# Half-size loads for the early expert weights, and the unit of four experts moved to second place

## The edit

`used` now releases the two slots of a block loaded whole at their own steps, the first after the even step and the second after the odd one. `blocks` loads in halves, all first halves ahead of all second ones, for the `w1` blocks of unit 1, the first `w1` blocks of unit 2 and the second `w2` blocks of unit 0. The unit of four experts with ranks 20 to 23 moves from third to second place.

```diff
     def used(self, key, part):
 
         for one in self.weights[key][1]:
-            if one.part == part or (one.part is None and part == 1):
-                for i in one.slots:
-                    self.spent_at[i] = self.n
+            if one.part == part:
+                self.spent_at[one.slots[0]] = self.n
+            elif one.part is None:
+                self.spent_at[one.slots[part]] = self.n
...
-        MAIN_UNITS = [(0, 2, 0, 64), (5, 2, 0, 64), (20, 4, 0, 32), (2, 1, 0, 128), (7, 2, 0, 64), (24, 4, 0, 32), (3, 1, 0, 128),
+        MAIN_UNITS = [(0, 2, 0, 64), (20, 4, 0, 32), (5, 2, 0, 64), (2, 1, 0, 128), (7, 2, 0, 64), (24, 4, 0, 32), (3, 1, 0, 128),
                       (9, 2, 0, 64), (28, 4, 0, 32), (4, 1, 0, 128), (11, 2, 0, 64), (13, 2, 0, 64), (15, 2, 0, 64), (17, 3, 0, 32)]
...
+        EARLY = [(1, 0), (1, 2), (1, 4), (1, 6), (2, 0)]
...
-                        p.blocks(keys, srcs, [None if fixed else r0 + n for n in range(lanes)], homes)
+                        p.blocks(keys, srcs, [None if fixed else r0 + n for n in range(lanes)], homes, x.first and (i, k) in EARLY)
...
-                            p.blocks(keys, srcs, [None if fixed else r0 + n for n in range(lanes)], [p.home() for n in range(lanes)], x.first and i == LAST and k == 4)
+                            p.blocks(keys, srcs, [None if fixed else r0 + n for n in range(lanes)], [p.home() for n in range(lanes)], x.first and i in (0, LAST) and k == 4)
```

## The program it belongs to

```python
def moe(h, router_w, router_b, w1, b1, w2, b2):       # h: 256 x 1024
    logits = h @ router_w + router_b                  # 32 experts
    top_v, top_i = lax.top_k(logits, 4)
    gates = softmax(top_v)
    ...                                               # sort (token, expert) pairs by expert
    def expert_block(xb, e):                          # w1[e]: 1024 x 2048, w2[e]: 1024 x 1024
        hid = xb @ w1[e] + b1[e]
        return clamped_swiglu(hid[:, :1024], hid[:, 1024:]) @ w2[e] + b2[e]
    ...
    return segment_sum(ys[dest] * gate, tok_sorted)
```

## Baseline

| what | value |
|---|---|
| time, median of 3 runs | 1820.24 us (1819.69 to 1823.36) |
| span of the profiled execution | 1818.1 us |
| TensorE busy | 1654.9 us (91%) |
| bytes moved | 546.95 MB, 301 GB/s over the span |
| share of the chain that ended last | PE 64%, DMA 20% |
| DMA by stretch of 6 us, from 252 to 318 us | 411, 46, 0, 309, 429, 434, 433, 411, 111, 164, 434 GB/s |
| gather, gates, scatter of one unit in the chain | 3.97, 0.34, 0.45 and 3.56 us |
| flip of one unit | 0.95 to 1.17 us |

### Profiler output for the unedited kernel

The page is one execution under the profiler, slowest core; times in us unless marked ns, Lnnn a source line. Parts: engine busy times, 40 slices in busy tenths (PEclk is TensorE's granted clock), DMA queues, the critical chain, the costliest instruction groups (busy, mean ns, idle before and its releaser), DMA issues.

```text
span 1818.1 us, 19674 instructions
## 1 busy us (share of the span) xinstructions
PE 1654.9 (91%) x8178; PEld 1004.8 (55%) x8178; DVE 480.2 (26%) x1012; ACT 263.0 (14%) x554; POOL 145.7 (8%) x277
## 2 busy tenths in 40 slices
PE   5999999949997699948899996899999999999997
PEld 2644674414343154413344442377778888888886
DVE  5656421202121102202111220245576212211101
ACT  2114321101011011101011110023213100200000
POOL 6673000000000000000000000010002000000000
PEclk8999999979998799978999998999999999999998
DMA  9567478999999999999999999963452344534340
GB/s 375 204 234 263 168 306 349 428 419 424 425 426 428 426 428 424 424 428 427 421 427 426 427 427 427 419 242 120 158 180 99 134 144 162 209 118 160 139 162 24
DMA packets 93916, 546.95 MB, mean 301 GB/s; under 512 B 6539, under 2 KB 18455, under 8 KB 62844
## 3 DMA queue, kind: packets, MB, share of 16 engines
q1 hardware_dynamic: 88960, 529.82, 72.0%
q0 software_dynamic: 4128, 14.42, 2.2%
q10 hardware_dynamic: 732, 1.38, 0.2%
HBM read 540.33 MB, written 7.62 MB: 301 GB/s over the span
## 4 chain that ended last, share of the span: by engine, by line
PE 64%; DMA 20%; DVE 1%; SPq 1%; issue 0%; ACT 0%; DVEq 0%
PE PS L1408 16%; DMA arena<-in_w 11%; DMA ring<-in_w 9%; PE PS L2368 8%; PE PS L1433 8%; PE PS L2202 4%; PE PS L2394 4%; PE PS L2215 3%; PE PS L2223 3%; PE PS L1384 2%; PE PS L1444 2%; PE PS L2209 2%; PE PS L1418 2%; PE PS L2358 2%; PE PS L2231 2%; PE PS L2249 1%
## 5 line engine op out<-in xcount | busy, mean ns | idle before, releaser
L1408 PE MATMUL PS<-arena 128*64 128x512 f32 (+2 forms) x984 | 271.2, 651 | 60.1 <-DMA ring<-in_w 39.7
L1408 PE MATMUL PS<-ring,arena 128*64 128x512 f32 (+2 forms) x928 | 220.7, 636 | 41.8 <-DMA arena<-in_w 29.0
L1408 PEld LDWEIGHTS PS<-arena 128*64 128x64 f32 (+2 forms) x984 | 84.1, 139 | 201.1 <-issue 200.5
L1433 PE MATMUL PS<-ring,arena 128*64 128x512 f32 (+2 forms) x576 | 143.2, 628 | 11.4 <-DMA ring<-in_w 7.2
L2368 PE MATMUL PS<-arena,ring 128*128 128x256 f32 x704 | 152.5, 379 | 0.0
L1680 DVE TENSOR_SCALAR arena<-PS 128x512 f32<-128x512 f32 x28 | 19.4, 691 | 501.7 <-PE PS L1418 501.7
L1408 PEld LDWEIGHTS PS<-ring,arena 128*64 128x64 f32 (+2 forms) x928 | 67.1, 134 | 152.0 <-issue 151.5
L2368 PEld LDWEIGHTS PS<-arena,ring 128*128 128x128 f32 x704 | 133.6, 190 | 18.1
L1433 PE MATMUL PS<-arena 128*32 128x512 f32 (+2 forms) x392 | 96.1, 619 | 8.7 <-DMA ring<-in_w 5.0
L1433 PEld LDWEIGHTS PS<-ring,arena 128*64 128x64 f32 (+2 forms) x576 | 46.4, 138 | 88.1 <-issue 88.1
L2202 PE MATMUL PS<-arena,ring 128*128 128x256 f32 x384 | 85.0, 380 | 0.7 <-DVE arena L2673 0.7
(11 more groups left out here) (479 smaller groups left out, 2051.5 us busy)
## 6 DMA issues: line engine op xcount, KB each, us to landing
ring<-in_w SPq DMA_DIRECT2D x92, 2048.0 KB, 22.1
arena<-in_w SPq DMA_DIRECT2D x74, 2048.0 KB, 22.9
ring<-in_w_ada SPq DMA_DIRECT2D x24, 1024.0 KB, 8.6
arena<-in_w SPq DMA_DIRECT2D x24, 1024.0 KB, 20.2
cst<-in_w SPq DMA_DIRECT2D x24, 1024.0 KB, 20.7
ring<-in_w_in SPq DMA_DIRECT2D x22, 1024.0 KB, 13.7
ring<-in_w_up SPq DMA_DIRECT2D x20, 1024.0 KB, 8.7
ring<-in_w_gate SPq DMA_DIRECT2D x16, 1024.0 KB, 7.0
```

The lines of the kernel that those rows point to most:

```text
L1408: m = pe.matmul(bank(("up", i, b))[rows[n], :], xs[:, k, rows[n]], tiles[n][:, b * 512:(b + 1) * 512], start=k == 0, stop=False, skip_grou ...
L1433: m = pe.matmul(bank(("down", i, c))[rows[n], :], actT[:, k, rows[n]], tiles[n][:, a:a + 512], start=k == 0, stop=k == 7, skip_group_check ...
```

## Timing with the edit

New time over old: 1.0039, so close to no change.

The changed kernel takes 1826.66 us (median of 7 runs, 1825.47 to 1829.86). The kernel before takes 1820.71 us beside it. The ratio is 1.0039, with a 95% interval of 1.0029 to 1.0048: slower by 0.39%, about 7 us by the ratio and 6 us by the medians. One of the seven runs of the kernel before took 3795.16 us and is left out of the ratio. The profiled spans are 1824.4 us and 1818.1 us.

What follows compares the result with a forecast made beforehand. The prediction took the weight stream as the bound from 310 to 1180 us. An early loss of 1.4 us plus a late stall of 3 us made 4.4 us, rounded down for slack: 1824 us, range 1817 to 1830.

Steps and rivals of the forecast that it cites:

- bound by the weight stream: From 310 to 1180 us the queue carries 425 GB/s, so only filling or opening holes in the stream changes the time.
- The early part: Ahead of 310 us: only 10 halves placed before a home freed at 304.3 us is needed; 1.4 us behind at 309.7 us.
- the early halves gain nothing: Second unit's first halves start about 5 us early, after step 0, but by 309.7 us the stream is 1.4 us behind.
- The late stall: At the one-expert unit, TensorE needs about 54 us a unit against 39 then 49 us of weights: 0 to 5 us, likeliest 3.
- the sum: Early loss plus late stall over the whole kernel: 1.4 + 3 = 4.4 us slower, rounded down for unseen slack.
- The faster side: Late stall absent and halves closing some 5 us of the early hole: about 1815 us; chance 0.2 of over 0.2% faster.

## Afterwards

### Why the prediction was right, and which term was too small

**What bounds the kernel.** The prediction said that the expert stage is bound by the weight stream, so that only holes in it count (a hole is a stretch in which the queue has nothing that it may load; a unit is one to four experts that are computed side by side). This held. The changed kernel has 7.8 us more of holes (30.8 against 23.0 us), and is slower by a ratio of 1.0039, which is 7 us. In the six variants the time followed the holes of the one profiled execution only to within 4 us (with the order alone changed there are 12 us more of holes than in the kernel before, and about 8 us were lost), so they say where the time goes, and the timed runs how much.

**The main cause.** The kernel is slower because the new order of units opens a hole in the weight stream at 580 us, 5.3 us long, that the kernel before doesn't have. The queue loads a unit's up weights (`w1`) beside the down weights (`w2`) of the unit before it. A load of 2 MB takes 4.9 us at 425 GB/s; an expert has four of them for `w1` and two for `w2`. In the new order the one-expert unit comes with the down weights of only two experts, 8 loads or 39 us, and the unit of two behind it with those of one expert, 10 loads or 49 us. TensorE takes 54 us for each, as the starts of three units' up steps show in the changed kernel:

```profile
468.38 6.87 PE PS L1410 x16
522.44 7.02 PE PS L1410 x32
576.84 7.00 PE PS L1410 x64
```

So I estimate that it falls about 20 us behind the stream before the next unit of four; the eight homes, 39 us of loads, hide most of that. In the kernel before, the same one-expert unit comes with the down weights of four experts, 59 us, and then 49 us, which is what TensorE needs. The queue is in order, and at 580 us it meets the third `w1` group of that next unit of four, whose homes (buffers of 2 MB) still hold the unit's first group. TensorE is busy without a break, and the stream loses 5.3 us; a smaller hole of 1.1 us stands at 528 us, where the queue waits for the first two up steps of the unit of two. Two changes show that this reaches the end. With only that group loaded in halves besides, the hole shrank from 5.3 to 2.1 us and the ratio fell from 1.0039 (1.0029 to 1.0048) to 1.0021 (1.0012 to 1.0030), 3.3 us. With a unit of three experts put ahead of the one-expert unit, both holes went, and the ratio was 0.9994; the same move in the kernel before, which has no such hole, gave 1.0006. With the order alone changed, and no early halves, the kernel was slower too, 1.0045, with a hole of 5.5 us at 584 us.

**The early part.** The prediction said that releasing and loading halves lets the stream start 5 us earlier, but that issuing the first halves of all four experts ahead of all second halves let it place only 10 MB, and not 12, before it needs a home that the second unit's own step 0 releases; net 1.4 us worse. The trace shows that step: the queue issues ten half loads, stops, and goes on at 306.22 us. The profile has 24.4 us of early holes (up to 310 us) against 21.1 us. Of these 3.3 us I put some 1.5 us down to the gather ahead of unit 0, which the change doesn't touch: it took 5.57 us where it took 4.04 us before, with a lower clock granted for part of it. With one more group in halves, in an execution whose gather took 4.04 us, the early holes are 22.8 us (12.9 and 9.9 us), 1.7 us more than before. Issuing the two halves of each block in a row instead, again with a gather of 4.04 us, let the queue issue twelve before it stopped and made the early holes 18.5 us and the ratio 1.0015. So it is the order of the halves in the queue that costs. The prediction's words that the early halves gain nothing hold against the kernel before, but not under the new order: with the order alone changed, further holes of 7.0 us stand from 330 to 378 us, which the changed kernel doesn't have.

**The term that was too small.** The late stall was put at 0 to 5 us, likeliest 3. It measured 6.4 us (5.3 and 1.1), and 4.5 us net of the two small holes (1.9 us) that the kernel before has and the changed one hasn't. The prediction had the mechanism, 39 us and then 49 us of weights against 54 us of TensorE each, and expected the eight homes to cover nearly all of it; but it named no load at which the queue would stand and took the size as an estimate. The load is one of the unit of four behind the small units, at 580 us, and the hole there alone is longer than the 3 us. With the terms as the traces have them, the sum is 1.7 + 4.5 = 6.2 us in place of 4.4, that is 1820.24 + 6.2 = 1826.4 us, with 1826.66 us measured. That it comes so close is in part luck, as each trace is of one execution.

**The faster side.** The prediction gave a faster kernel a chance of 0.2, if the halves closed some 5 us of the early hole and no late stall stood. With the halves and the order of before, they closed 3.7 us, and the stream that had come ahead stood 5.9 us at 362 to 372 us, where it had stood 1.1 us. The ratio was 0.9993 (0.9984 to 1.0003), no gain that the runs can tell from none.

### What to carry to other kernels

When a stream of loads is the bound and its queue is in order, write down for each load which step frees its buffer, and compare that step's time with the time at which the stream arrives there. Follow the whole stretch in which the compute per unit exceeds the loads per unit, to the next large unit: here 5.3 of the 6.4 us were lost there, and not where the backlog grew. Letting the stream start earlier was worth nothing here, since it then met the next buffer that is still in use.

### What was not expected of the hardware

**The clock at one place varies from execution to execution.** Work that nothing had changed, 32 matmuls of the gather ahead of the first unit, took 4.04 us in six of the eight profiled kernels and 5.57 us in the changed kernel, and in the one with the unit of three experts moved to fourth place. The chain of the latter, and that of the kernel before:

```profile
253.54 5.57 PE PS L1386 x32
```

```profile
256.64 4.04 PE PS L1384 x32
```

The stretches around it, of the kernel before and then of the changed one:

```profile
254.00:258.00 4.00, 3.11 (x30) 2.71 (x29) 3.31 (x28) 3.56 (x7) 0.00 (x0) 1.00 0.99 420
258.00:262.00 4.00, 4.00 (x33) 3.11 (x34) 0.94 (x7) 2.78 (x8) 0.00 (x0) 1.00 0.18 70
```

```profile
254.00:258.00 4.00, 3.11 (x26) 2.71 (x24) 3.35 (x28) 3.60 (x7) 0.00 (x0) 0.86 1.01 430
258.00:262.00 4.00, 4.00 (x27) 4.00 (x26) 0.00 (x0) 1.50 (x4) 0.00 (x0) 0.71 0.15 55
```

In the changed kernel the granted clock was 0.86 and 0.71 in these stretches and 1.00 right after, that is the lower level of 1.2 GHz for a part of them and 2.4 GHz then; in the kernel before it was 1.00 throughout. TensorE was busy for 3.11 of the 4 us from 254 to 258 us in both, so its busy time doesn't tell the two apart. The Trainium skill, "TensorE: Matmul & The Clock Gate", section "What's actually happening", says that how many matmuls run cold at a kernel's start is run-variable. Here the middle of a kernel varied in the same way, 5.57 against 4.04 us. The start of the gather also varied, from 253.45 to 257.73 us over the eight profiles, though nothing ahead of it differs between the kernels. So a difference of about 4 us between two single executions says little.

**One core sustains more than 420 GB/s from HBM, and half loads cost about one per cent of it.** From 312 to 366 us the kernel before moves 428 GB/s in loads of mostly 2 MB, the changed one 423 GB/s, nearly all of it in 1 MB loads. The order of units is not the reason: with the order alone changed, and whole loads, the stretch from 314 to 330 us has 429 GB/s, and 424 in the changed kernel. Over 54 us that is 54 x 5/428 = 0.6 us, too little to be the cause, and it was in no term of the sum.

```profile
312.00:366.00 54.00, 54.00 (x286) 24.83 (x286) 10.91 (x20) 7.26 (x15) 0.00 (x0) 0.97 1.01 428
```

```profile
312.00:366.00 54.00, 28.85 (x164) 7.73 (x168) 0.00 (x0) 0.00 (x0) 0.00 (x0) 0.72 1.01 423
```

The Trainium skill, "DMA: Bandwidth & Descriptors", section "Where 436 GB/s comes from", puts the ceiling of the ports into SBUF at 435 GB/s. It also says that between HBM and SBUF a limit of about 358 GB/s binds, which it gets by sharing one HBM stack between two cores. Here one core works, and the stream held 425 GB/s for 870 us in the kernel before: that is under the 435 and well over the 358, so for a core alone the measurement decides against the lower limit.
